# GpSimd adds the gated embedding into h and pools over two tokens; x of the second phase is loaded in quarters

## The edit

- The gate stage: VectorE still makes (tanh + 1) * pe. The add into h is no longer its second operation (a multiplication by 0.5 and an add) but a plain f32 add on GpSimd. The factor 0.5 is applied to the embedding input p, once for each tile and layer, by one VectorE operation (`half`, 128 partitions by 1024 or 256 elements, bf16), placed in the output projection ahead of the gate stage.
- Pooling with window 2 (chunks 0 and 1 of each tile): the subtraction runs on GpSimd.
- The second loads of x for tiles 2 and 3, each one transfer of 2 MB, become four of 512 KB each, two steps apart; the first quarter of tile 2 is at step 18 instead of 16, the first quarter of tile 3 at step 26 instead of 24.
- Two groups of sums for norms stand one step later.

The diff, without the declarations and waits that only follow from it:

```diff
@@ -139,24 +139,24 @@
         if ph == 0:
             extra = spread("square", 1, 0, range(0, 2), 4) + [(2, sums(1, 0, range(8)) + [("root", ((1, 0),))])] + spread("scale", 1, 0, [3], 8) + [(8, [("inputs",)])]
         else:
-            extra = ([(i, [("scale", 3, 0, 2 * i + 2), ("scale", 3, 0, 2 * i + 3)]) for i in range(3)] + [(1, sums(1, 2, range(4, 8)) + [("root", ((1, 2),))])]
-                     + spread("scale", 0, 2, (3, 5, 7, 9)) + [(6, [("store", 0, 0)]), (10, [("store", 0, 1)]), (16, [("again", 2)])]
-                     + spread("scale", 1, 2, (11, 13, 15, 17)) + [(14, [("store", 1, 0)]), (18, [("store", 1, 1)]), (24, [("again", 3)])])
+            extra = ([(i, [("scale", 3, 0, 2 * i + 2), ("scale", 3, 0, 2 * i + 3)]) for i in range(3)] + [(1, []), (2, sums(1, 2, range(4, 8)) + [("root", ((1, 2),))])]
+                     + spread("scale", 0, 2, (3, 5, 7, 9)) + [(6, [("store", 0, 0)]), (10, [("store", 0, 1)]), (24, [("again", 2, 3)])] + [(18 + 2 * q, [("again", 2, q)]) for q in range(3)]
+                     + spread("scale", 1, 2, (11, 13, 15, 17)) + [(14, [("store", 1, 0)]), (18, [("store", 1, 1)]), ] + [(26 + 2 * q, [("again", 3, q)]) for q in range(4)])
         o += staggered(even_steps(a), [even_steps(u) for u in more], 4, extra)
-        o += staggered([[("out", a, 0, k)] for k in range(8)], [[[("out", u, 0, k)] for k in range(8)] for u in more], 8)
+        o += staggered([[("out", a, 0, k)] for k in range(8)], [[[("out", u, 0, k)] for k in range(8)] for u in more], 8, [(7, [("half", u, 0) for u in [a] + more])])
         o += gates(a, more, 0, spread("scale", a, 1, (11, 12, 13, 14)))
         extra = ([(1, sums(b, 1, range(4, 8)) + (sums(S, 1, range(8)) if ph else []) + [("root", tuple((u, 1) for u in more))])]
                  + [e for u in more for e in spread("scale", u, 1, (2, 3, 4, 5))])
         o += staggered(odd_steps(a), [odd_steps(u) for u in more], 6, extra)
-        extra = []
+        extra = [(7, [("half", u, 1) for u in [a] + more])]
         if ph == 0:
-            extra = ([(0, [("early", 2)])] + spread("square", S, 0, (1, 2, 3, 4)) + [(5, sums(S, 0, range(8)))]
+            extra = extra + ([(0, [("early", 2)])] + spread("square", S, 0, (1, 2, 3, 4)) + [(5, sums(S, 0, range(8)))]
                      + spread("square", 2, 0, (8, 9, 10, 11)) + [(10, sums(2, 0, range(4))), (12, sums(2, 0, range(4, 8)) + [("root", ((S, 0), (2, 0)))])]
                      + spread("scale", 2, 0, (13, 14, 15, 15)))
         o += staggered([[("out", a, 1, k)] for k in range(8)], [[[("out", u, 1, k)] for k in range(8)] for u in more], 8, extra)
         if ph == 0:
             o += gates(a, more, 1, [(0, [("early", 3)])] + spread("scale", S, 0, (1, 2, 3, 4)) + spread("square", 3, 0, (10, 11), 4)
-                       + [(12, sums(3, 0, range(8)) + [("root", ((3, 0),))]), (15, [("scale", 3, 0, 0), ("scale", 3, 0, 1)])])
+                       + [(13, sums(3, 0, range(8)) + [("root", ((3, 0),))]), (15, [("scale", 3, 0, 0), ("scale", 3, 0, 1)])])
         else:
             o += gates(a, more, 1, spread("scale", a, 2, (11, 12, 13, 14)) + [(13, [("store", a, 0)]), (15, [("store", a, 1)])])
     o += sums(3, 2, range(4, 8)) + sums(S, 2, range(8)) + [("root", ((3, 2), (S, 2)))]
...
@@ -413,7 +417,7 @@
             mm.then_inc(*up("pgate", (t, l, oc)))
             use(pe, t, (f"ple{l}", oc), ("pple", (t, l, oc)))
             b = take(("ple", t, l, oc), ("gp", (t, l, oc)))
-            pe.wait_ge(*past(f"pin{su(t)}", (t, l)))
+            pe.wait_ge(*past("half", (t, l)))
             for k in range(2):
                 mm = pe.matmul(b[:, 0:T(t)], lhsT=wt(t, (f"ple{l}", oc), k), rhs=pT[su(t)][:, k, 0:T(t)], start=(k == 0), stop=(k == 1))
             mm.then_inc(*up("pple", (t, l, oc)))
...
@@ -578,9 +583,10 @@
                 act.wait_ge(*past("hn", (t, 2, 4 * half + 3)))
                 act.dma_start(out=y_p[t, :, half * 2048:(half + 1) * 2048], in_=h[t][:, 4 * half:4 * half + 4, :].rearrange("p k t -> p (k t)")).then_inc(*up(f"yst{t}a", t, 16))
 
-        def again(t):
-            act.wait_ge(*past(f"yst{t - 2}a", t - 2))
-            act.dma_start(out=h[su(t)][:].rearrange("p k t -> p (k t)"), in_=xp[t]).then_inc(*up(f"again{t}", t, 16))
+        def again(t, q):
+            if q == 0:
+                act.wait_ge(*past(f"yst{t - 2}a", t - 2))
+            act.dma_start(out=h[su(t)][:, 2 * q:2 * q + 2, :].rearrange("p k t -> p (k t)"), in_=xp[t, :, 1024 * q:1024 * (q + 1)]).then_inc(*up(f"again{t}", t, 16))
 
         stages = {"square": square, "root": root, "store": store, "again": again, "g": g, "z": z, "conv": conv, "cg": cg, "az": az, "lnvar": lnvar, "lnroot": lnroot,
                   "lnx": lnx, "out": out, "gate": gate, "u": u, "zz": zz}
@@ -716,13 +722,10 @@
             dve.tensor_tensor(out=x, in0=bank(("out", t, l, oc))[:, 0:T(t)], in1=x, op=ALU.add).then_inc(*up("hmid", (t, l, oc)))
 
         def gate(t, l, oc):
-            x, hx = at[c.where("at", ("tg", t, l, oc))][:, 0:T(t)], h[su(t)][:, oc, 0:T(t)]
+            x = at[c.where("at", ("tg", t, l, oc))][:, 0:T(t)]
             dve.wait_ge(*past("tg", (t, l, oc)))
             dve.wait_ge(*past("pple", (t, l, oc)))
             dve.scalar_tensor_tensor(out=x, in0=x, scalar=1.0, in1=bank(("ple", t, l, oc))[:, 0:T(t)], op0=ALU.add, op1=ALU.mult).then_inc(*up("gp", (t, l, oc)))
-            dve.wait_ge(*past("gp", (t, l, oc)))
-            dve.wait_ge(*past("hb", (t, l, oc)))
-            dve.scalar_tensor_tensor(out=hx, in0=x, scalar=0.5, in1=hx, op0=ALU.mult, op1=ALU.add).then_inc(*up("hend", (t, l, oc)))
 
         def u(t, m):
 
...
@@ -746,14 +751,8 @@
                 dve.tensor_copy(out=tails[:, m, :], in_=row[:, 512:528]).then_inc(*up("keep", (t, m)))
             cur = u_new(t, m)
             dst = flat(t, stat[su(t)][:, m, 0:T(t)])
-            dve.wait_ge(*past("psum", (t, 1, 7)))
-            if gr == 0:
-                prev = row[:, 15:527] if t < S else row[:, 16:384].rearrange("p (s l) -> p s l", l=23)[:, :, 14:22]
-                dve.tensor_tensor(out=dst, in0=prev, in1=cur, op=ALU.subtract).then_inc(*up("pd0" if t == 0 else "pd", (t, m)))
-                if t == 0:
-                    dve.wait_ge(*past("pd0", (t, m)))
-                    dve.memset(stat[0][:, m, 0:1], 0.0).then_inc(*up("pd", (t, m)))
-            else:
+            if gr > 0:
+                dve.wait_ge(*past("psum", (t, 1, 7)))
                 x = take(("win", t, m), ("pd", (t, m)))
                 n = 512 if t < S else 368
                 if t in (1, 2, 3):
@@ -772,6 +771,12 @@
                     dve.wait_ge(*past("pf", m))
                     dve.scalar_tensor_tensor(out=stat[0][:, m, 0:16], in0=row[:, 16:32], scalar=-float(w), in1=first16[:], op0=ALU.mult, op1=ALU.add).then_inc(*up("pd", (t, m)))
 
+        def half(t, l):
+
+            p = pT[su(t)][:, :, 0:T(t)]
+            dve.wait_ge(*past(f"pin{su(t)}", (t, l)))
+            dve.tensor_scalar(out=p, in0=p, scalar1=0.5, scalar2=None, op0=ALU.mult).then_inc(*up("half", (t, l)))
+
         def map_(t, gr):
             for m in (2 * gr, 2 * gr + 1):
                 dve.wait_ge(*past("pmap", (t, m)))
...
@@ -809,11 +814,26 @@
             pool.dma_start(out=pT[su(t)][:, :, 0:T(t)], in_=src).then_inc(*up(f"pin{su(t)}", (t, l), 16))
 
         def gate(t, l, oc):
+            x, hx = at[c.where("at", ("tg", t, l, oc))][:, 0:T(t)], h[su(t)][:, oc, 0:T(t)]
+            pool.wait_ge(*past("gp", (t, l, oc)))
+            pool.wait_ge(*past("hb", (t, l, oc)))
+            pool.tensor_tensor(out=hx, in0=x, in1=hx, op=ALU.add).then_inc(*up("hend", (t, l, oc)))
             if oc == 7 and (l == 0 or t < 2):
                 pool.wait_ge(*past("pple", (t, l, 7)))
                 embedding(*((t, 1) if l == 0 else (t + 2, 0)))
 
         def u(t, m):
+            if m < 2:
+                row = u_row(t, m)
+                prev = row[:, 15:527] if t < S else row[:, 16:384].rearrange("p (s l) -> p s l", l=23)[:, :, 14:22]
+                pool.wait_ge(*past("ue", (t, m)))
+                if t in (0, 2):
+                    pool.wait_ge(*past("before", (t, m)))
+                pool.wait_ge(*past("psum", (t, 1, 7)))
+                pool.tensor_tensor(out=flat(t, stat[su(t)][:, m, 0:T(t)]), in0=prev, in1=u_new(t, m), op=ALU.subtract).then_inc(*up("pd20" if t == 0 else "pd2", (t, m)))
+                if t == 0:
+                    pool.wait_ge(*past("pd20", (t, m)))
+                    pool.memset(stat[0][:, m, 0:1], 0.0).then_inc(*up("pd2", (t, m)))
             if (t, m) == (1, 0):
                 pool.dma_start(out=glu_s[:].rearrange("p j t -> p (j t)"), in_=stb).then_inc(*up("stb", 0, 16))
             if (t, m) == (1, 4):
```

More of the change, by code:

```diff
@@ L299, in x_there, with pooled @@
         return past("hend", (t, n - 1, k))
+    def pooled(t, m):
+        return past("pd2" if m < 2 else "pd", (t, m))
     def ph(t):
@@ L438, in map_ @@
                 for k in range(2):
```

(13 more changed lines are left out.)

## What the kernel has to compute

```python
h = x
for i in range(2):
    hn = rmsnorm(h, norm_g[i])
    if i == 0:   # gated short conv (a) beside GLU -> depthwise conv of width 31 -> LayerNorm (b)
        y = concat(y_a, y_b)
        out = y @ w_out_even
    else:        # u, z = split(hn @ w_in_odd)
        # four channel groups, windows w = 2, 4, 8, 16 (trailing means over tokens), minus the token
        # then a map for each group, a scale, and the gate silu(z)
        out = (y_c * silu(z)) @ w_out_odd
    h = h + out
    pe = p[i] @ ple_proj[i]                         # p: 256 features for each token
    h = h + pe * sigmoid(h @ ple_gate[i])           # the gated embedding
y = rmsnorm(h, final_norm_g)
```

## The kernel as it stood

| | |
|---|---|
| median of 3 runs | 867.03 us (858.87 to 869.56) |
| profiled execution, its own time | 859.37 us |
| its span on the slowest core | 857.8 us (cores 848.9 to 857.8) |
| granted TensorE clock, mean of each core | 0.941 to 0.950 |
| TensorE matmuls | 725.4 us (85%) |
| VectorE (DVE) | 445.2 us (52%) |
| ScalarE (ACT) | 328.7 us (38%) |
| GpSimd (POOL) | 63.6 us (7%) |
| the chain that ended last | PE 51%, DVE 18%, issue 12%, ACT 9%, DMA 6% |

### Its profile

One profiled execution on the slowest core, in us unless ns is written; L12 is line 12 of the kernel. 1 busy time (PEld: TensorE's weight loads), 2 busy tenths in 40 slices (PEclk: granted clock), 3 DMA queues, 4 the chain that ended last, 5 costly groups with the idle time before them and its releaser, 6 DMA issues.

```text
span 857.8 us, 14342 instructions; the slowest of 8 cores (848.9 to 857.8 us)
## 1 busy us (share of the span) xinstructions
PE 725.4 (85%) x4080; PEld 330.9 (39%) x4080; DVE 445.2 (52%) x833; ACT 328.7 (38%) x585; POOL 63.6 (7%) x99
## 2 busy tenths in 40 slices
PE   1889999999879889986999599799968799999761
PEld 0234444343324334432455254345424344454330
DVE  0422357844565863642644258773436657744355
ACT  2613344243442215546433243353343322233433
POOL 3200000000100300000000000000001000000000
PEclk9989999999989989997999799999989799999986
DMA  8789624452452455722699926264134154610014
GB/s 217 139 173 194 133 50 74 74 80 34 72 91 50 74 83 139 172 38 43 121 200 231 262 67 167 50 84 82 30 50 74 31 103 95 128 33 1 1 50 175
DMA packets 32122, 85.06 MB, mean 99 GB/s; under 512 B 4768, under 2 KB 17568, under 8 KB 30368
## 3 DMA queue, kind: packets, MB, share of 16 engines
q0 software_dynamic: 13392, 45.85, 32.7%
q1 hardware_dynamic: 17792, 29.90, 12.9%
q10 hardware_dynamic: 864, 8.39, 2.6%
HBM read 107.50 MB, written 11.86 MB: 139 GB/s over the span
## 4 chain that ended last, share of the span: by engine, by line
PE 51%; DVE 18%; issue 12%; ACT 9%; DMA 6%; SPq 2%; DVEq 2%; ACTq 1%
PE bank L338 16%; PE bank L403 13%; PE bank L412 8%; PE bank L428 5%; DVE at L722 4%; DVE h L725 3%; PE bank L363 3%; PE bank L347 3%; ACT at L555 3%; DMA Z<-glu_s 2%; DVE dt L764 2%; DMA Z<-glu 2%; DMA h<-xp 2%; PE bank L418 2%; DVE rows L616 2%
## 5 line engine op out<-in xcount | busy, mean ns | idle before, releaser
L338 PE MATMUL bank<-rows,wring 128*128 128x512 bf16 (+1 forms) x1280 | 257.1, 358 | 13.9 <-ACT at L517 3.4
L338 PEld LDWEIGHTS bank<-rows,wring 128*128 128x128 bf16 x1280 | 116.1, 100 | 148.0 <-issue 37.7
L412 PE MATMUL bank<-rows,wring 128*128 128x512 bf16 (+1 forms) x640 | 142.1, 367 | 26.9 <-ACT at L555 26.9
L403 PE MATMUL bank<-rows,wring 128*128 128x512 bf16 (+1 forms) x640 | 120.4, 349 | 2.2 <-DVE dt L675 1.7
L472 ACT ACTIVATE stat<-h 128x512 bf16<-128x512 f32 (+1 forms) x104 | 56.2, 553 | 152.3 <-DVE h L725 137.5
L722 DVE SCALAR_TENSOR_TENSOR at<-at,bank 128x512 f32<-128x512 f32 x80 | 48.5, 606 | 110.3 <-ACT at L555 107.7
L412 PEld LDWEIGHTS bank<-rows,wring 128*128 128x128 bf16 x640 | 60.1, 102 | 99.3 <-issue 46.5
L805 POOL DMA_DIRECT2D wring<-wts x82 | 43.6, 534 | 630.7 <-PE bank L338 344.2
L428 PE MATMUL bank<-rows,wring 128*128 128x512 bf16 (+1 forms) x320 | 71.9, 369 | 13.6 <-DVE rows L616 12.8
L403 PEld LDWEIGHTS bank<-rows,wring 128*128 128x128 bf16 x640 | 57.2, 98 | 64.2 <-issue 5.7
L716 DVE TENSOR_TENSOR h<-bank,h 128x512 f32<-128x512 f32 x80 | 46.6, 607 | 60.9 <-PE bank L403 56.7
(11 more groups left out here) (92 smaller groups left out, 559.6 us busy)
## 6 DMA issues: line engine op xcount, KB each, us to landing
wring<-wts POOLq DMA_DIRECT2D x82, 512.0 KB, 5.9
Z<-glu SPq DMA_DIRECT2D x64, 135.0 KB, 6.7
wide<-xp SPq DMA_DIRECT2D x2, 2048.0 KB, 10.5
y_p<-h ACTq DMA_DIRECT2D x4, 1024.0 KB, 7.6
h<-xp ACTq DMA_DIRECT2D x2, 2048.0 KB, 10.9
y_p<-h SPq DMA_DIRECT2D x4, 1024.0 KB, 3.9
Z<-glu_s SPq DMA_DIRECT2D x16, 151.5 KB, 9.1
h<-xp SPq DMA_DIRECT2D x4, 512.0 KB, 14.5
```

Of the source, the lines that this page charges most:

```text
L338: mm = pe.matmul(b[:, 0:T(t)], lhsT=wt(t, chunk, k), rhs=src[:, k, 0:T(t)], start=(k == 0), stop=(k == 7))
L403: mm = pe.matmul(b[:, 0:T(t)], lhsT=wt(t, chunk, k), rhs=yc(t)[:, k, 0:T(t)], start=(k == 0), stop=(k == 7))
L412: mm = pe.matmul(b[:, 0:T(t)], lhsT=wt(t, (f"gate{l}", oc), k), rhs=hb(t)[:, k, 0:T(t)], start=(k == 0), stop=(k == 7))
```

## A guess before measuring

The prediction took the gate stages to be bound by a loop through three engines, not the matmuls. Terms of 35 + 3 - 7 - 2 = +29 us, less a little slack, took 867 to 892 us, range 871 to 912.

## Timing with the edit

New time over old: 1.0361, so slower.

The changed kernel took 898.03 us (median; 896.0 to 904.25), the kernel before 867.96 us in the same comparison (858.87 to 869.56): a ratio of 1.0361, 95% interval 1.0265 to 1.0457, so it is slower. The ratio and its interval are of the fast executions alone; the longest of the changed kernel's four, 904.25 us, had cores of one die at a lower clock and is not in them. The profiled execution of the changed kernel took 900.05 us, with cores of 886.4 to 898.5 us. The median core went from 855.7 to 891.7 us, 36 us more; the medians of the timed runs lie 30 us apart, and the four runs of the kernel before spread over 11 us (its profiled one, 858.87 us, is the lowest).

A forecast was written before the change was run, and what follows sets the result against it.

The forecast's parts named there:

- The gate stages go at the loop's pace, not TensorE's.: Gate stages: tanh to next tanh takes 2.93 us against TensorE's 2.16 us; the square waits 137.5 us for h.
- The add's duration: Add into h on GpSimd: 1.15 us plus 0.1 us hand-overs, 0.55 us more per long step; 35 us and 3 us.
- VectorE's relief buys nothing there.: Gate-stage loop: VectorE gets rid of 0.70 us a step but sits idle there, so nothing is gained.
- The smaller and later loads of x give 7 us back.: Convolution: quartered, later loads take traffic from the shifted copies its matmuls waited 9.0 + 3.2 us for; 7 us saved.
- The pooling on GpSimd may save 2 us.: Pooling: eight subtractions taken from VectorE may save 2 us.
- The sum: Whole kernel: 35 + 3 - 7 - 2 = +29 us, less a little for slack; 867 becomes about 892 us.
- slack that the loop might have: Gate-stage loop: a little off the +29 us where the profiled loop had slack, 867 becoming about 892 us.
- The strongest way to the other side: Gate stages and convolution: 0.9 us add, hand-overs like VectorE's, +13 us for 64 steps; all 12 us wait gone; near 865 us.

## Review

### Why the prediction was right

**The main cause.** The kernel became slower because each step of the gate stages goes through a loop: ScalarE's tanh, VectorE's product, the add into h, and ScalarE's square of that h, behind which the next tanh stands in ScalarE's order of work. The change gave the add to an engine that needs 1.27 us for it instead of 0.70 us. The step went from 2.93 to 3.54 us and the four gate stages grew by 41.5 us. With the add alone put back on VectorE the kernel took 851.2 us against 860.3 us before any change, with stages of the old length; with the add alone moved to GpSimd it took 905.5 us. And with the square of each chunk placed behind the tanh of the next chunk, which takes the add out of the loop, the kernels with the add on GpSimd and on VectorE took 792.1 and 793.2 us. Of the 41.5 us in the gate stages 6 were left then, and the smaller loads of x, which only the first of the two has, made up for them.

**"The gate stages go at the loop's pace, not TensorE's."** Right. The prediction took it from the distance of two tanh, 2.93 us, beside TensorE's 2.16 us, and from the 137.5 us that the square waited for h. With the loop opened by that reordering, the steps in which only one tile is in the gate stage fell to TensorE's 2.15 us in both kernels, and the four stages of the kernel before went from 234 to 159 us together.

**The add's duration: 35 us for 64 long steps and 3 us for 16 short ones.** The add was taken as 1.15 us, from the only GpSimd operation with two inputs in the trace, and 0.1 us for slower hand-overs: 0.55 us a step. Measured were 1.27 us, so 0.57 more than VectorE's 0.70, and 0.04 us for the hand-overs: 0.61 us. The two parts missed in opposite ways, so that the step's sum is nearer than its parts. On the 128-token tile the add took 0.46 us where nothing disturbed it, against VectorE's 0.30, near the 0.2 us that the short steps were given; the two sizes give (1.27 - 0.46) / 384 = 2.1 ns for an element and about 0.19 us fixed. The Trainium skill, GPSIMD Engine Reference, section 3.1 (Elementwise — side-by-side cycle accounting), has 4497 ns for an f32 tensor_tensor add of 2048 elements and puts its cost for an element down to the two inputs; that is, as an estimate, 2.2 ns an element. The trace agrees with its 2.1 ns.

**What was left out of that term: the two engines disturb each other.** Where VectorE runs the next norm's scaling, with two f32 inputs from SBUF, beside GpSimd's add, both become slower. The timeline of VectorE in the first gate stage, kernel before and then the changed kernel, there with its two scalings together and the second by itself:

```profile
232.93 1.41 DVE L616 SCALAR_TENSOR_TENSOR rows<-h,pars,rt 128x512 bf16<-128x512 f32 x2
```

```profile
235.15 2.42 DVE L622 SCALAR_TENSOR_TENSOR rows<-h,pars,rt 128x512 bf16<-128x512 f32 x2
...
235.81 1.76 DVE L622 SCALAR_TENSOR_TENSOR rows<-h,pars,rt 128x512 bf16<-128x512 f32 x1
```

Two scalings take 2.42 us instead of 1.41 us, and all of the excess is in the second: the first, which had started before the add, keeps its 0.74 us, and the second, which started while the add ran, takes 1.76 us. GpSimd's add at that moment takes longer too, which is in the loop (timeline of GpSimd, same kernel):

```profile
235.45 1.57 POOL L820 TENSOR_TENSOR h<-at,h 128x512 f32<-128x512 f32 x1 [1.77 <-DVE at L728]
```

That is 0.3 us more for each of the four steps beside such scalings. With it the first stage adds up: fifteen steps of 0.61 us and four times 0.3 make 10.4 us, measured were 10.3. The whole term was predicted at 38 us and measured 41.5 us; the mutual slowing had no place in it. The Trainium skill, SBUF — State Buffer, section "SBUF: two separate sides", says that GpSimd and a VectorE operation with two SBUF inputs share a port pair as a lock, and that whichever starts first has it for the whole instruction while the other is blocked. The trace agrees on who loses: in the changed kernel, over all cores, the 40 scalings of 512 tokens that had started before a long add kept 0.74 to 0.75 us, and the 40 that started during one took 1.75 to 1.76 us. It does not show a full block, nor that the order of the starts decides always. The scaling that started at 235.81 us ended 0.55 us behind the add, which ended at 237.02 us, and not 0.74 us behind it; the add became 0.3 us longer, where the first scaling still had 0.45 us to run. And in the reordered kernel a scaling that started 0.58 us before an add (at 387.57 us on core 0) took 2.42 us.

**"VectorE's relief buys nothing there."** Right: it did 33 us less work, and its idle time before the product of the gate (L728) grew from 110 to 202 us. With the loop opened the relief bought nothing either: the gate stages of the kernel with the add on GpSimd were 6 us longer than those of the kernel with it on VectorE.

**"The smaller and later loads of x give 7 us back."** Right in place and size for the loads by themselves. With only the loads changed the kernel took 0.9913 of the time before, 7 us, and the stretch to the third gate stage lost 7.3 us. In the whole change the median core's stretch lost 4.7 us, and on the core that ended last it was 186.6 us, as long as on the median core before. So in the whole change the loads gave the slowest core less than the 7 us, and perhaps nothing. Whether the smaller size or the later start gives the gain was not separated.

**"The pooling on GpSimd may save 2 us."** Not shown. All parts but the add together gave 9 us (0.9901, 0.9885 to 0.9918), the loads alone 7 us (0.9913, 0.989 to 0.9936). The difference is about what was predicted, but the two intervals overlap, so it is not clear of noise, and the pooling was not measured apart from the halving and the moved sums.

**The sum.** The terms of +35, +3, -7 and -2 us make +29, and 867 + 29 = 896 us. The prediction took off 4 us more, to 892, for slack that the loop might have. No such slack shows: the steps went from 2.93 to 3.54 us from the beginning of each stage on. Measured were 898 us and +30 us in the medians. That +29 and +30 lie so close is luck in part, as three of the four runs of the kernel before took 867 to 870 us. In the later comparisons it took 860.3 us, which 896 to 900 us exceed by 36 to 40 us, and by the median core of the profiled executions it was +36 us. Both the gains outside the gate stages (9 us predicted, 5.5 measured) and the gate stages' loss (38 and 41.5) were off by 3.5 us, and both in the same direction.

**The strongest way to the other side** was an add of 0.9 us with hand-overs no longer than VectorE's, and all 12 us of the convolution's waits gone, near 865 us. Neither half came true: the add took 1.27 us, and the convolution still waited 9.8 us for its copies, of 12.3.

### What to carry to other kernels

Before an operation is moved to a slower engine that has time, look whether it lies in a loop between engines: compare the step of the stage in the chain of waits with the busy time of each engine in one step. Here no engine was full (TensorE 2.16 us of 2.93, VectorE 1.4, ScalarE 1.2), so freeing VectorE could give nothing, and each 0.1 us of latency came back 64 times and more. After any such change compare the stages and not only the whole: two of the kernels here end 1 us apart because a loss of 6 us and a gain of 5 us cancel. The remedy was in the order of one queue: an engine that works in order should not wait for the end of chunk k before it starts chunk k + 1; with the dependent square placed one chunk later the kernel before took 0.922 of its time, and the slower engine cost 6 us in the gate stages instead of 41.5.

### What the runs showed of the hardware

- A GpSimd add of f32 tensors of 128 x 512 took 1.27 us, and of 128 x 128 0.46 us, where VectorE took 0.70 and 0.30 us. The hand-over from VectorE to GpSimd and on to ScalarE cost 0.04 us more than from VectorE to itself and on to ScalarE.
- GpSimd's add and VectorE operations with two f32 inputs from SBUF slowed each other: in the changed kernel a scaling that started while the add ran took 1.76 us instead of 0.74, one that started before it was not slowed, and the add took 1.57 us instead of 1.27. VectorE's product, which has one of its inputs in PSUM, was not slowed: in the reordered kernel it ran beside the add 81 times over the cores and stayed at 0.68 to 0.69 us.
